# A chained recurrence and its chunk inverses in a long float32 kernel: work of each inverse round in another order, and the second branch computed in chunk halves

## What was changed

In the rounds of branch a, GpSimd cuts the masks of all four units step by step (all of the 16-blocks, all of the 32, all of the 64) ahead of scaling the queries. Keys and values are transposed behind the last squaring and emptied by VectorE ahead of the first join. The joined result stays in `g_R`, and GpSimd copies it into the inverse's diagonal blocks. The Gram products of the next round are issued ahead of the last products of this one, and VectorE forms the next systems there; the query products stay behind them. In branch b, the products within chunks are formed as 64x64 halves, as are the outputs from them. The state sums alternate between the two halves of the rows. All products with states of one step precede all products within chunks. The state sums of the next step are issued after this step's outputs. There are four state buffers in place of three, the zero state and its clearing go, and the last state, which nothing reads, isn't formed.

```diff
-        (i <= j) & same(QC),
+        np.concatenate([in_half((i <= j) & same(QC))] * 2, 1),
...
-    g_vB = [view(f"g_vB_{e}", r, [P, 2, P], at=at + 5120) for e, (r, at) in enumerate(g_at)]
+    g_vB = [view(f"g_vB_{e}", r, [P, 2, P], at=at + 1024) for e, (r, at) in enumerate(g_at)]
...
+    hwithin = view("hwithin", 0, [P, NT, HEADS, HF], at=8192)
+    hstate = [view(f"hstate{b}", 5, [P, HEADS, P], at=4096 * b) for b in range(4)]
...
         for n in range(0, 2 * HEADS, 4):
             for e in range(4):
                 pool.wait_ge(sem("g_M"), 2 * (n + e) + 2)
+                if n:
+                    pool.wait_ge(sem("g_uwpe"), n + e - 3)
                 part(e, nm16[e][:, 1], 0).then_inc(sem("g_M16"), 1)
             if n == 0:
...
-                pool.wait_ge(sem("g_zero"), 4)
-            pool.wait_ge(sem("g_M16"), n + 4)
+                pool.wait_ge(*after("g_zero", 4))
+            for e in range(4):
+                part(e, below[e][:, 0], 1).then_inc(sem("g_M32"), 1)
+            for e in range(4):
+                part(e, below[e][:, 1], 2).then_inc(sem("g_M64"), 1)
+            pool.wait_ge(sem("g_M64"), n + 4)
...
                 pool.tensor_tensor(q, q, gs[e][0][:], ALU.mult).then_inc(sem("g_qdec"), 1)
             pool.wait_ge(sem("g_qdec"), n + 4)
             for e in range(4):
+                pool.wait_ge(sem("g_J1"), n + e + 1)
                 if n:
-                    pool.wait_ge(sem("g_TYpe1"), n + e - 3)
-                part(e, below[e][:, 0], 1).then_inc(sem("g_M32"), 1)
-                part(e, below[e][:, 1], 2).then_inc(sem("g_M64"), 1)
+                    pool.wait_ge(sem("g_uwpe"), n + e - 3)
+                for r in HALVES:
+                    pool.tensor_copy(gs[e][7][r, :, r], g_R[e][r]).then_inc(sem("g_Rd"), 1)
...
         def grams(n, es):
             for e in es:
                 two(e, 0, 256, lambda c: (tile(n, 1, e, c), tile(n, 1, e, c)), "g_gram")
+        def query_products(n, es):
             for e in es:
                 if n:
                     pe.wait_ge(sem("g_uw"), 2 * (n - 4 + e) + 2)
...
                 pe.wait_ge(sem("g_8"), n + e + 1)
                 pe.wait_ge(sem("g_R4"), n + e + 1)
                 blocks(e, 1, 0, lambda c, r: (nm2[e][r, 0, c], g_R[e][r, c]), "g_R8pe")
+            if n == 0:
+                pe.wait_ge(sem("silu2"), 3 * HEADS // 2)
+                pe.wait_ge(*after("l2_mul", 2 * HEADS))
+            for e in EE:
+                pe.wait_ge(sem("g_R8"), n + e + 1)
+                two_T(e, 1, 0, lambda c: tile(n, 1, e, c))
+                two_T(e, 1, 256, lambda c: tile(n, 2, e, c), "g_kvT")
             for lv in range(2):
                 for e in EE:
                     pe.wait_ge(sem(("g_R8", "g_J0")[lv]), n + e + 1)
                     blocks(e, 0, P, lambda c, r: (below[e][r, lv, c], g_R[e][r, c]), f"g_TYpe{lv}")
                 for e in EE:
                     pe.wait_ge(sem(f"g_TY{lv}"), n + e + 1)
+                    if lv == 0:
+                        pe.wait_ge(sem("g_kv"), n + e + 1)
                     blocks(e, 1, 0, lambda c, r: (nm2[e][r, 0, c], nm2[e][r, 1, c]), f"g_Jpe{lv}")
             for e in EE:
-                pe.wait_ge(sem("g_J1"), 2 * (n + e) + 2)
+                pe.wait_ge(sem("g_J1"), n + e + 1)
                 for c in range(2):
-                    pe.matmul(bank(e, 0)[UP, c * HF:c * HF + HF], gs[e][7][UP, c, UP], ident[UP, UP], start=True, stop=True)
-                    mm = pe.matmul(bank(e, 1)[UP, c * HF:c * HF + HF], gs[e][2][LOW, c, UP], gs[e][7][LOW, c, LOW],
-                                   start=True, stop=True)
+                    pe.matmul(bank(e, 0)[UP, c * HF:c * HF + HF], g_R[e][UP, c], ident[UP, UP], start=True, stop=True)
+                    mm = pe.matmul(bank(e, 1)[UP, c * HF:c * HF + HF], gs[e][2][LOW, c, UP], g_R[e][LOW, c], start=True, stop=True)
                 mm.then_inc(sem("g_TYpe2"), 1)
             for e in EE:
                 pe.wait_ge(sem("g_TY2"), n + e + 1)
-                pe.wait_ge(sem("g_Y2"), n + e + 1)
+                pe.wait_ge(*after("g_Y2", n + e + 1))
                 for c in range(2):
                     mm = pe.matmul(bank(e, 1)[UP, c * HF:c * HF + HF], nm2[e][UP, 0, c], nm2[e][UP, 1, c], start=True, stop=True)
                 mm.then_inc(sem("g_Jpe2"), 1)
-            if n == 0:
-                pe.wait_ge(sem("silu2"), 3 * HEADS // 2)
-                pe.wait_ge(*after("l2_mul", 2 * HEADS))
-            for e in EE:
-                two_T(e, 0, 0, lambda c: tile(n, 1, e, c))
-                two_T(e, 0, 256, lambda c: tile(n, 2, e, c), "g_kvT")
+            if n + 4 < 2 * HEADS:
+                grams(n + 4, EE)
             for e in EE:
                 pe.wait_ge(sem("g_J2"), n + e + 1)
-                pe.wait_ge(sem("g_kv"), n + e + 1)
+                pe.wait_ge(*after("g_Rd", 2 * (n + e) + 2))
                 two(e, 1, 0, lambda c: (gs[e][7][:, c], g_vB[e][:, c]))
                 two(e, 1, 256, lambda c: (g_kS[e][:, c], gs[e][7][:, c]), "g_uwpe")
             if n + 4 < 2 * HEADS:
-                grams(n + 4, EE)
+                query_products(n + 4, EE)
...
             pe.wait_ge(*after("h_kdev", h + 1))
             for t in range(NT):
-                ts = slice(t * P, t * P + P)
-                mm = pe.matmul(psum[h][:, ts], hexp[:, h, ts], hqT[:, h, ts], start=True, stop=True)
+                for r in HALVES:
+                    ts = slice(t * P + r.start, t * P + r.stop)
+                    mm = pe.matmul(psum[h][r, t * HF:t * HF + HF], hexp[:, h, ts], hqT[:, h, ts], start=True, stop=True)
             mm.then_inc(sem("h_in"), 1)
         stage(wait=False)
-        for t in range(NT):
-            for s in range(2):
-                for h in range(HEADS):
-                    if h % 4 == 0:
-                        if t:
-                            pe.wait_ge(*after("hs_S", HEADS * (2 * (t - 1) + s) + 4 * (h // 4) + 4))
-                        else:
-                            pe.wait_ge(*after("h_mask", 2 * s + h // 4 + 1))
-                    r = slice(s * QC, s * QC + QC)
-                    mm = pe.matmul(psum[2 * s + h // 4][:, (h % 4) * P:(h % 4) * P + P], hkd[r, h, t], hv[r, t, h * P:h * P + P],
-                                   start=True, stop=True)
-                    if h % 4 == 3:
-                        mm.then_inc(sem("hs_kv"), 1)
-            if t == 0:
-                pe.wait_ge(*after("h_mask", HEADS))
+        def chunk_sums(t):
+            chunks = range(2 if t < NT - 1 else 1)
+            for hg in range(2):
+                if t:
+                    pe.wait_ge(*after("hs_S", HEADS * (2 * t - 1) + 4 * hg + 4))
+                else:
+                    pe.wait_ge(*after("h_mask", 2 + hg + 1))
+                for h in range(4 * hg, 4 * hg + 4):
+                    for s in chunks:
+                        mm = pe.matmul(psum[2 * s + hg][:, (h % 4) * P:(h % 4) * P + P], hkd[HALVES[s], h, t],
+                                       hv[HALVES[s], t, h * P:h * P + P], start=True, stop=True)
+                        if h % 4 == 3:
+                            mm.then_inc(sem("hs_kv"), 1)
...
+        def from_states(t):
             for h in range(HEADS):
...
                 if h % 4 == 0 and t >= 2:
                     pe.wait_ge(*after("hs_o", 2 * (t - 2) + h // 4 + 1))
-
                 pe.wait_ge(*after("hs_S", HEADS * 2 * t + h + 1))
-                for s in range(2):
-                    r = slice(s * QC, s * QC + QC)
-                    pe.matmul(bk[r, cs], hqT[:, h, t * P + s * QC:t * P + s * QC + QC], hstate[(2 * t + s) % 3][:, h],
-                              start=True, stop=False, skip_group_check=True)
-                mm = pe.matmul(bk[:, cs], hintra[:, t, h], hv[:, t, h * P:h * P + P], start=False, stop=True,
-                               skip_group_check=True)
+                for s, r in enumerate(HALVES):
+                    if t or s:
+                        mm = pe.matmul(bk[r, cs], hqT[:, h, t * P + s * QC:t * P + s * QC + QC], hstate[(2 * t + s) % 4][:, h],
+                                       start=h % 4 == 0, stop=False, skip_group_check=True)
+            mm.then_inc(sem("hs_read"), 1)
+        def from_chunks(t):
+            for h in range(HEADS):
+                bk, cs = out_bank(t, h)
+                for s, r in enumerate(HALVES):
+                    mm = pe.matmul(bk[r, cs], hwithin[r, t, h], hv[r, t, h * P:h * P + P], start=t == 0 and s == 0 and h % 4 == 0,
+                                   stop=True, skip_group_check=True)
                 if h % 4 == 3:
                     mm.then_inc(sem("hs_ope"), 1)
-        stage()
...
+        chunk_sums(0)
+        pe.wait_ge(*after("h_mask", HEADS))
+        for t in range(NT):
+            from_states(t)
+            from_chunks(t)
+            if t < NT - 1:
+                chunk_sums(t + 1)
+        stage(wait=False)
+        pe.wait_ge(*after("hs_S", HEADS * (2 * NT - 1)))
```

(84 more changed lines are left out.)

## The program it belongs to

```python
def gated_delta_rule(q, k, v, g, beta):              # branch a
    ...
    a_low = jnp.where(strict, jnp.einsum('bhnid,bhnjd->bhnij', kb, k) * decay, 0.0)
    rhs = jnp.concatenate([v * beta[..., None], kb * jnp.exp(cum)[..., None]], axis=-1)
    sol = lax.linalg.triangular_solve(eye + a_low, rhs, left_side=True, lower=True)
    u, w = sol[..., :dv], sol[..., dv:]
    qk_intra = jnp.where(causal, jnp.einsum('bhnid,bhnjd->bhnij', q, k) * decay, 0.0)
    ...                                              # then a scan over the chunks

def hgrn2_chunked(q, k, v, log_f):                   # branch b
    cum = jnp.cumsum(log_f, axis=-2)
    q_in, k_in = q * jnp.exp(cum), k * jnp.exp(-cum)
    intra = jnp.where(causal, jnp.einsum('bhnid,bhnjd->bhnij', q_in, k_in), 0.0)
    k_dec = k * jnp.exp(last - cum)
    def step(state, xs):
        qi, ki, vi, ai, di = xs
        o = jnp.einsum('bhcd,bhde->bhce', qi, state) + jnp.einsum('bhij,bhje->bhie', ai, vi)
        state = di[..., :, None] * state + jnp.einsum('bhcd,bhce->bhde', ki, vi)
        return state, o
```

## Where the time went without the edit

| what | value |
|---|---|
| median of three runs | 2339.74 us |
| the profiled execution's own time | 2337.96 us |
| span of the profile | 2336.1 us |
| TensorE matmul busy | 2217.8 us (95%) |
| VectorE busy | 1487.6 us (64%) |
| ScalarE busy | 1251.5 us (54%) |
| GpSimd busy | 282.8 us (12%) |
| TensorE busy in 920 to 1042 us (the four rounds and what ends them) | 105.9 of 122 us |
| TensorE busy in 1345 to 1388 us (the walk of branch b) | 42.2 of 43 us |

### Profiler output for the unedited kernel

How to read it: one execution, slowest core, us unless ns; L and a number is a source line. 1 busy time by engine, 2 the same in 40 slices (tenths; PEclk the granted TensorE clock), 3 DMA queues, 4 the chain that set the end, 5 groups by cost and what they waited for, 6 DMA issues and landing times. The chain is left out here.

```text
span 2336.1 us, 31679 instructions
## 1 busy us (share of the span) xinstructions
PE 2217.8 (95%) x12322; PEld 1746.0 (75%) x12322; DVE 1487.6 (64%) x1887; ACT 1251.5 (54%) x1696; POOL 282.8 (12%) x309
## 2 busy tenths in 40 slices
PE   8999999999999999989999999999995999999994
PEld 6878658777777777888888878888774777777773
DVE  3534852559887677655324664354437999898886
ACT  4333642478874445642324413244434888888884
POOL 2000000023320212420000000000010211222210
PEclk9999999999999999999999999999996999999997
DMA  6222103422224433011222303334236999999994
GB/s 234 72 68 95 36 19 97 135 91 90 90 82 135 158 115 127 21 38 54 90 91 92 107 1 119 116 109 144 73 111 246 398 407 410 402 407 396 397 405 183
DMA packets 119795, 377.43 MB, mean 162 GB/s; under 512 B 9608, under 2 KB 38592, under 8 KB 94464
## 3 DMA queue, kind: packets, MB, share of 16 engines
q1 hardware_dynamic: 106432, 332.49, 38.7%
q0 software_dynamic: 12736, 37.00, 4.7%
q10 hardware_dynamic: 512, 6.34, 0.7%
HBM read 362.89 MB, written 21.02 MB: 164 GB/s over the span
## 5 line engine op out<-in xcount | busy, mean ns | idle before, releaser
L2314 DVE TENSOR_TENSOR w_lo<-raw,w_hi 128x2048 fp32r<-128x2048 f32 x117 | 267.9, 2290 | 457.3 <-ACT w_hi L1653 457.2
L1653 ACT ACTIVATE w_hi<-raw 128x2048 fp32r<-128x2048 f32 x117 | 223.8, 1913 | 403.5 <-PE bank L878 366.3
L878 PE MATMUL bank<-hT_hi,w_hi 128*128 128x512 f32 x512 | 201.0, 393 | 4.6 <-DVE hT_lo L2378 2.3
L878 PE MATMUL bank<-hT_hi,w_lo 128*128 128x512 f32 x512 | 200.2, 391 | 0.0
L878 PE MATMUL bank<-hT_lo,w_hi 128*128 128x512 f32 x512 | 200.1, 391 | 0.0
L1087 PE MATMUL bank<-hT_hi,w_hi 128*128 128x512 f32 x432 | 173.9, 402 | 0.9 <-DVE hT_lo L2378 0.9
L1087 PE MATMUL bank<-hT_hi,w_lo 128*128 128x512 f32 x432 | 168.2, 389 | 0.0
L1087 PE MATMUL bank<-hT_lo,w_hi 128*128 128x512 f32 x432 | 168.2, 389 | 0.0
L3162 DVE TENSOR_TENSOR e_lo<-eraw,e_hi 128x2048 fp32r<-128x2048 f32 x62 | 141.9, 2290 | 35.3 <-ACT e_hi L2194 35.3
L3046 DVE TENSOR_TENSOR e_lo<-raw,e_hi 128x2048 fp32r<-128x2048 f32 x64 | 146.4, 2288 | 9.5 <-ACT e_hi L2177 9.2
L3046 DVE TENSOR_TENSOR w_lo<-raw,w_hi 128x2048 fp32r<-128x2048 f32 x64 | 144.3, 2286 | 9.2 <-ACT w_hi L2177 9.2
(11 more groups left out here) (605 smaller groups left out, 5225.8 us busy)
## 6 DMA issues: line engine op xcount, KB each, us to landing
raw<-expert_w_gate SPq DMA_DIRECT2D x64, 1024.0 KB
raw<-expert_w_up SPq DMA_DIRECT2D x64, 1024.0 KB
eraw<-expert_w_down SPq DMA_DIRECT2D x64, 1024.0 KB
raw<-w_in SPq DMA_DIRECT2D x40, 1024.0 KB
raw<-even_w_in SPq DMA_DIRECT2D x18, 1024.0 KB
raw<-odd_w_in SPq DMA_DIRECT2D x16, 1024.0 KB
raw<-even_w_out SPq DMA_DIRECT2D x8, 1024.0 KB
raw<-odd_w_out SPq DMA_DIRECT2D x8, 1024.0 KB
```

Of the source, the lines that this page charges most:

```text
L878: mm = pe.matmul(out, st, mv, start=first and x == 0, stop=last and x == 2)
L1653: act.activation(split_to(m)[0][:], raw[n % RAW][:], ACT.Copy).then_inc(sem("hi_done"), 1)
L2314: dve.tensor_tensor(split_to(m)[1][:], raw[split_of[m] % RAW][:], f32(split_to(m)[0][:]), ALU.subtract).then_inc(sem("lo_done"), 1)
```

## On the chip

The kernel now needs 1.3% less time.

The changed kernel took 2307.03 us (median of four runs, 2306.46 to 2310.15), against 2339.51 us before (four runs). The ratio is 0.987 with a 95% interval of 0.9858 to 0.9882, so the change takes 32.5 us off the median.

A forecast was written before the change was run, and what follows sets the result against it. Both changed stretches were taken as bound by TensorE or chains passing through it. Gains of 14 (rounds), 3.6 (chunk products) and 17 us (steps) sum to 35 us off 2339.7, predicting 2305 us, range 2296 to 2320.

The forecast's parts named there:

- Branch b's chunk products as halves: Branch b's chunk products: two 64-wide halves running beside each other take half of 7.31 us, giving 3.6 us.
- four products: Branch b: four products with states in 0.44 us, read as showing that column halves overlap.
- Branch b's steps: Branch b's four steps: 9.72 to about 5.3 us each, 18 us gained, about 10 without row-half overlap; counted 17.
- The overlap of row halves: Branch b's state sums: if row halves overlap too, they need 1.75 instead of 3.50 us a step.
- The rounds: Branch a's four rounds: about 4 us gained in each of the first three, 2 to 3 in the last, together 14.
- The gain is at the end of a round, and the middle gives nothing.: Branch a: end saves 2.0 us transposes, about 1.4 waiting, under 1 last join; VectorE's scaling holds the middle about as long.
- the mask waits: Branch a's rounds: TensorE waited 7.6 us for GpSimd's masks; cutting the masks early was to remove this.
- The other side: VectorE's scaling and GpSimd's inverse copies add 4 and 3 us a round, branch b unchanged: 2350 us; slower by over 0.2%: 0.03.

## Afterwards

### Why the prediction came close, and which of its terms were off

The prediction was 2305 us, a gain of 35 us; measured were 2307.03 us and 32.5. The direction was right, and both stretches gained by what was named for them; the first round failed, and one cause of branch b's gain was left unnamed. The main cause of the gain is branch b, 19.2 of the 31.7 us that lie in the two changed stretches: with the rounds changed and branch b as before, the kernel took 2326.03 us and branch b 46.98 us, against 2307.03 and 27.79 with both. Within branch b the largest part is that products of one shape stand together: alternating the shapes again gave back 8.3 us.

**Branch b's chunk products as halves, forecast -3.6 us.** Measured 7.31 to 3.95 us, -3.4. With whole products put back, branch b was 3.7 us longer. The forecast's ground, that products in two halves of the columns overlap, holds; its row of "four products" is two float32 products, each of two instructions.

**Branch b's steps, forecast 9.72 to 5.3 us, counted with a discount as 17 us.** A step came to 5.78 us. The overlap of row halves, on which the forecast had hedged, is real: 32 instructions of alternating halves take 2.06 us, and 16 of one half take 2.05. The step missed by 0.5 us because each of the three groups (sums, products with states, products within chunks) takes 1.9 to 2.0 us, not the 1.75 that halving the old sums gave. TensorE sets the step, as forecast; VectorE works 4.40 us of it. The prediction gave a reason only for the sums, 1.75 us a step. Its 5.3 us also needed the other two groups to fall from 6.30 us (1364.06 - 1357.76) to about 3.5, and for this it named no cause but overlap. That part is the larger, and its cause is another: the products with states and within chunks alternated head by head, 6.30 / 8 = 0.79 us a head before. Put back to alternating in the changed kernel, with the same halves, a head took 0.73 instead of 0.475 us and branch b 8.3 us more. The Trainium skill, page "TensorEngine Tiling (Array Packing)", section Key Properties, says that a change of tiling mode drains TensorE. The trace agrees as far as the price goes, 0.26 us for each head and step that the grouping saves; no row shows the drain itself. The Trainium skill, page "TensorE: Matmul & The Clock Gate", section "Why this matters for your kernels", also says that small-K matmuls in different row groups run at once and that one alone takes the time of a full one; the 2.06 us for both halves and the 2.05 for one agree.

**The rounds, forecast -4 us in each of the first three and 2 to 3 in the last, 14 together.** Measured from near block to near block, the first round gained nothing (36.22 to 36.32 us, and 37.9 and 37.8 in two more traces with the same rounds), the next two 4.7 us each (30.97 to 26.25), and the last 3.2. The sum is 12.5 us in the compared profiles and 10.7 to 12.5 over the traces. The step that failed is the first round, forecast at -4 us like a steady one. Its end got 3.6 us shorter, as forecast, but its middle, from the last squaring to the last join, took 12.8 instead of 9.1 us. The transposes of the values there wait 1.9 us for ScalarE's SiLU, and VectorE's split of a weight tile stands ahead of the scaling. These had lain beside or behind the joins and now lie ahead of the first one. The 1.5 us between 36.3 and 37.8 are the clock: in every trace TensorE's granted clock is 0.50 (1.2 GHz) for about 3.4 us of the first round, the kernel before included. In the kernel after that stretch begins behind the 1.9 us of waiting and falls on the transposes, which VectorE's split hides; in the two longer traces it begins after 1.4 us and three times 0.55 us of waiting for the scaled values and falls on a join. The steady and the last rounds gave about 2 us more than forecast, so that half of what the first round lacked was made up by luck.

**"The gain is at the end of a round, and the middle gives nothing."** This held. In a steady round, the middle (last squaring to last join) took 968.09 - 960.99 = 7.10 us before and 971.42 - 964.05 = 7.37 after, and the end (last join to next near block) 983.58 - 968.09 = 15.49 and 981.91 - 971.42 = 10.49. VectorE's rows of the kernel before, then after:

```profile
960.99 0.29 DVE L2836 TENSOR_TENSOR g_R<-bank,g_R 128x128 f32<-128x128 f32 x1 [0.16 <-PE bank L1200]
...
968.09 2.53 DVE L2853 TENSOR_TENSOR gs<-bank,g_R 64x128 f32<-64x128 f32 x8 [1.81 <-PE bank L1200]
...
983.58 0.99 DVE L2782 TENSOR_TENSOR nm<-bank,masks 128x128 f32<-128x128 f32 x4 [1.35 <-PE bank L1200]
```

```profile
964.05 0.29 DVE L2885 TENSOR_TENSOR g_R<-bank,g_R 128x128 f32<-128x128 f32 x1 [0.16 <-PE bank L1212]
...
971.42 0.99 DVE L2885 TENSOR_TENSOR g_R<-bank,g_R 128x128 f32<-128x128 f32 x4 [1.81 <-PE bank L1212]
...
981.91 0.99 DVE L2832 TENSOR_TENSOR nm<-bank,masks 128x128 f32<-128x128 f32 x4 [1.52 <-PE bank L1212]
```

What causes it was shared out too simply, with the mask waits as a thing that only the early masks remove. Two parts of the change remove them. Turning keys and values in mid-round alone, in the kernel before, shortened a steady round from 30.97 to 27.64 us; cutting the masks early alone, to 28.78. Both with the rest gave 26.25, and the masks' order taken out again left 26.25. So the large part in the rounds is the moved transposes and scaling. They fill the time in which TensorE waited for GpSimd and leave the 1.4 us of waiting at the end behind. Forming the next systems under the last products gave nothing (26.25 us without it); TensorE is busy for 26.02 us of a steady round with it and without it. About 1.4 us of a round remains beside the moved transposes. VectorE's additions of the last join fell from eight in 2.53 us to four in 0.99, which is of that size; that part was not run alone, nor were the late masks and the late Gram products tried together, so it stays an inference.

**The other side.** The feared chain through VectorE's scaling and GpSimd's copies didn't form in steady rounds: there TensorE waits 0.2 us a round for the scaled values, against 1.4 before. The first round adds 1.6 us to that in the kernel after and 2.9 to 3.1 us in four other traces of these rounds, as they are or with one piece put back. The price of the feared side also doesn't add up: 4 and 3 us in each of four rounds, less the 14 gained, would be about 2354 us and not 2350.

### What to carry to other kernels

Group small TensorE products by shape, and alternate the halves inside a group: here 16 sums fell from 3.42 to 1.98 us by alternating halves, and a head's two shapes from 0.73 to 0.475 us by grouping. A busy share of 97% hides both, so look at the time of a known count of equal products. When two reorderings aim at one wait, take each out of the whole and try each alone; here one of them was worth 2.2 us a round alone and nothing beside the other. Forecast the first pass of a software pipeline by itself: here it gained nothing where the next two gained 4.7 us each.

### What the runs showed of the hardware that wasn't expected

- Sixteen 64-row products (32 instructions) took 3.42, 2.75 and 1.98 us with one, three and fifteen changes of the row half. The first two further changes saved 0.67 us and the next twelve only 0.77. So nearly half of the saving came with two changes; the cause of that was not tried.
- Accumulating 128x128 products ran in 0.42 us a head between products of another shape (1348.82 - 1348.40 in the kernel before), and in 1.98 / 8 = 0.25 us as a group.

```profile
1348.04 0.44 PE L1414 MATMUL bank<-hstate,hqT 128*64 128x128 f32 x4
...
1348.40 0.49 PE L1416 MATMUL bank<-hv,hintra 128*128 128x128 f32 x2
...
1348.82 0.44 PE L1414 MATMUL bank<-hstate,hqT 128*64 128x128 f32 x4
```

- A stretch of 3.4 us at a granted clock of 0.50 moved the length of one round by 1.5 us, by where it fell: on transposes that another engine's work hid, or on a join that nothing hid.
